# Gate, up and down products of each FFN in one block with the norms behind them

## What was changed

For each FFN one function, `gated_ffn`, replaces the two blocks: gate and up products, down products and the norm's tail stand in one block. One `Split` covers all 33 chunks, so the splitting loops run on over the border; the hidden rows' split waits for their gating product alone. Where there are two tiles, the down products go to banks 4 to 7, which the last gate and up chunk doesn't use; with four tiles, chunk 0 makes tiles 2 and 3 (banks 4 to 7) first and tiles 0 and 1 when the last banks have been read. `depth` is now the same for down products as for gate and up: one pair of buffers with four tiles, where it was two. The first half chunk of weights is split ahead of x. The tail of the norms takes its banks by `base`, and in the first FFN its small loads are issued at the start of the block. In the conv FFNs the buffers for hidden rows lie over two rows of the gains, which the tail uses as scratch afterwards.

```diff
-    def __init__(self, K, st, chunks, depth, rows=None):
-        self.K, self.first, self.rows = K, K.taken, rows
+    def __init__(self, K, st, chunks, depth, rows=None, over=None, bufs=None):
+        self.K, self.first, self.rows = K, K.taken, rows and (*rows, 0, None)[0:4] if rows and len(rows) == 2 else rows
         self.chunks, self.depth, self.nact, self.ndve = chunks, depth, 0, 0
         K.uniq += 1
         new = lambda name, *shape: st.enter_context(K.nc.sbuf_tensor(f"s{K.uniq}_{name}", [P, *shape], F32R))
-        self.hi, self.lo = new("w_high", 2 * depth, CH // 2), new("w_low", 2 * depth, CH // 2)
+        self.hi, self.lo = bufs or (new("w_high", 2 * depth, CH // 2), new("w_low", 2 * depth, CH // 2))
         if rows:
             tok = rows[0].shape[2]
-            self.xhi, self.xlo = new("x_high", 2 * depth, tok), new("x_low", 2 * depth, tok)
+            self.xhi, self.xlo = over or (new("x_high", 2 * depth, tok), new("x_low", 2 * depth, tok))
         self.half, self.high, self.low = K.free_sigs[11:14]
         for g in (self.half, self.high, self.low):
             g.base = g.n
         return c % self.depth * 2 + i
+    def act_half(self, act):
+
+        K = self.K
+        c, i = divmod(self.nact, 2)
+        n, b = self.first + c, self.at(c, i)
+        if i == 0:
+            act.wait_ge(K.landed[n % R], 16 * (n // R + 1))
+        if c >= self.depth:
+            act.wait_ge(*(K.used if i else self.half).at(c - self.depth + 1))
+        if self.rows and c >= self.rows[2]:
+            x, kts, first, made = self.rows
+            if made:
+                act.wait_ge(*made.at(c - first + 1))
+            K.nc.scalar.activation(self.xhi[:, b, :], x[:, kts[2 * (c - first) + i], :], ACT.Copy)
+        K.nc.scalar.activation(self.hi[:, b, :], self.source(c, i), ACT.Copy).then_inc(*self.high.up())
+        self.nact += 1
+
     def act(self, act, done):
+        while self.nact < 2 * min(done + self.depth + 1, self.chunks):
+            self.act_half(act)
+
+    def dve_half(self, dve):
+
         K = self.K
-        while self.nact < min(done + self.depth + 1, self.chunks):
-            c = self.nact
-            n = self.first + c
-            act.wait_ge(K.landed[n % R], 16 * (n // R + 1))
-            for i in range(2):
-                b = self.at(c, i)
-                if c >= self.depth:
-                    act.wait_ge(*(K.used if i else self.half).at(c - self.depth + 1))
-                if self.rows:
-                    x, kts = self.rows
-                    K.nc.scalar.activation(self.xhi[:, b, :], x[:, kts[2 * c + i], :], ACT.Copy)
-                K.nc.scalar.activation(self.hi[:, b, :], self.source(c, i), ACT.Copy).then_inc(*self.high.up())
-            self.nact += 1
+        c, i = divmod(self.ndve, 2)
+        b = self.at(c, i)
+        dve.wait_ge(*self.high.at(2 * c + i + 1))
+        if self.rows and c >= self.rows[2]:
+            x, kts, first, _ = self.rows
+            K.nc.vector.tensor_tensor(self.xlo[:, b, :], x[:, kts[2 * (c - first) + i], :], self.xhi[:, b, :],
+                                      ALU.subtract)
+        K.nc.vector.tensor_tensor(self.lo[:, b, :], self.source(c, i), self.hi[:, b, :], ALU.subtract)\
+            .then_inc(*self.low.up())
+        self.ndve += 1
     def dve(self, dve, done):
-        K = self.K
-        while self.ndve < min(done + self.depth + 1, self.chunks):
-            c = self.ndve
-            for i in range(2):
-                b = self.at(c, i)
-                dve.wait_ge(*self.high.at(2 * c + i + 1))
-                if self.rows:
-                    x, kts = self.rows
-                    K.nc.vector.tensor_tensor(self.xlo[:, b, :], x[:, kts[2 * c + i], :], self.xhi[:, b, :],
-                                              ALU.subtract)
-                K.nc.vector.tensor_tensor(self.lo[:, b, :], self.source(c, i), self.hi[:, b, :], ALU.subtract)\
-                    .then_inc(*self.low.up())
-            self.ndve += 1
-
+        while self.ndve < 2 * min(done + self.depth + 1, self.chunks):
+            self.dve_half(dve)
...
-def project_post_norm(K, st, hT, kts, x, out, n, cols, pairs, depth=2, loads=()):
+def post_norm(K, st, chunks, x, out, n, cols, pairs, loads=(), base=0):
 ...
-        extra = Modulation(K, pairs, len(kts) // 2, mod)
-        bank = lambda tt, q: K.ps[2 * tt + q]
+        extra = Modulation(K, pairs, chunks, mod, 4 - base)
+        bank = lambda tt, q: K.ps[base + 2 * tt + q]
+        spare = K.ps[7 - base]
...
-            pe.wait_ge(*K.load.at(16 * len(loads)))
-            nc.tensor.transpose(K.ps[7][:, 0:2 * KT], lines[:, :], K.ident[0:2 * KT, 0:2 * KT]).then_inc(*gained.up())
+            pe.wait_ge(*K.load.at(16 * (len(loads) + (2 if base else 0))))
+            nc.tensor.transpose(spare[:, 0:2 * KT], lines[:, :], K.ident[0:2 * KT, 0:2 * KT]).then_inc(*gained.up())
...
+    return tail, loads
+
+
+def project_post_norm(K, st, hT, kts, x, out, n, cols, pairs, depth=2, loads=()):
+
+    tail, loads = post_norm(K, st, len(kts) // 2, x, out, n, cols, pairs, loads)
     linear_rows(K, hT, kts, None, depth=depth, loads=loads, tail=tail)
...
-def passage(K, st, x, tts, gates, nxt, room):
+def passage(K, st, x, tts, gates, nxt, room, base=0):
...
-def conv_ffn(K, x, tts, hT, conv, gates, room, nxt=None):
-
+def conv_ffn(K, x, tts, hT, conv, gates, room, grow_at, nxt=None):
+
+    base = 0 if tts > TT else 4
+    K.uniq += 1
+    over = lambda depth, tok: [K.nc.alloc_sbuf_tensor_at(f"s{K.uniq}_hidden_{n}", [P, 2 * depth, tok], F32R,
+                                                         offset=grow_at + 4 * D * n) for n in range(2)]
     with ExitStack() as st:
         hid, = scratch(K, st, [P, FC // P, tts * P])
-        with ExitStack() as st2:
-            gated_hidden(K, st2, hT, hid, FC // 256, conv=conv)
-        linear_rows(K, hid, range(FC // P), None, tts=tts, tail=lambda s: passage(K, s, x, tts, gates, nxt, room))
+        gated_ffn(K, hT, hid, FC // 256, over, lambda s: passage(K, s, x, tts, gates, nxt, room, base), conv=conv, base=base)
...
-            with ExitStack() as st1:
-                late = norm_rows(K, st1, hb, 0)
-                gated_hidden(K, st1, a_cols, hid, FF // 256, late=late)
-            project_post_norm(K, st, hid, range(FF // P), hb, ha, 1, b_cols, 4)
+            tail, loads = post_norm(K, st, 3 * FF // 256, hb, ha, 1, b_cols, 4, base=4)
+            late = norm_rows(K, st, hb, 0, loads)
+            gated_ffn(K, a_cols, hid, FF // 256, lambda depth, tok: None, tail, late=late, base=4)
```

More of the change, by code:

```diff
@@ L464, in layer_norm @@
         K.v(dve, nc.vector.tensor_tensor(flat, flat, b, ALU.add))
-def gated_hidden(K, st, x, hid, chunks, conv=None, late=None):
+def gated_ffn(K, x, hid, chunks, over, tail, conv=None, late=None, base=0):
     nc = K.nc
     tok = x.shape[2]
-    seqs = tok // T
+    seqs, tts = tok // T, tok // P
+    depth = 1 if tok > T else 2
+    down = chunks
+    first = 2 * chunks
     side = x.rearrange("p k t -> p (k t)").rearrange("p (b s h t) -> p b s h t", b=2, s=2, h=2)
     centre, tapped, gated, free, xsplit, xlow = K.sig(6)
[L478 to L491, removed]
-                    for i in range(2):
-                        pe.wait_ge(*parts.low.at(4 * c + 2 * s + i + 1))
-                        b = parts.at(2 * c + s, i)
-                        for h in range(2):
[L496 to L520, removed]
@@ new lines, in gated_ffn, with bank, _, silu @@
+    with ExitStack() as st:
+        parts = Split(K, st, first + down, depth, (hid, range(first), first, free), over(depth, tok))
+        tail = tail(st)
+        K.uniq += 1
+        xhi, xlo = (st.enter_context(nc.sbuf_tensor(f"s{K.uniq}_x_{n}", [P, KT, tok], F32R)) for n in ("high", "low"))
+        def bank(c, s, h):
+            return K.ps[c % 2 * 4 + s * 2 + h][:, 0:tok]
+        read = tapped if conv else free
+        with K.begin() as block:
+            @block.tensor
+            def _(pe):
+                def products(c, i, tiles):
+                    b = parts.at(first + c, i)
+                    for tt in tiles:
+                        t = slice(tt * P, (tt + 1) * P)
+                        for h in range(2):
+                            n = slice(h * 512, (h + 1) * 512)
+                            for p, (xs, ws) in enumerate(((parts.xlo, parts.hi), (parts.xhi, parts.lo), (parts.xhi, parts.hi))):
+                                last = nc.tensor.matmul(K.ps[base + tt * 2 + h][:, :], xs[:, b, t], ws[:, b, n],
+                                                        start=(c == 0 and i == 0 and p == 0),
+                                                        stop=(c == down - 1 and i == 1 and p == 2))
+                    return last
+                for c in range(chunks):
+                    if c >= 2:
+                        pe.wait_ge(*read.at(c - 1))
+                    for s in range(2):
+                        for i in range(2):
```

(133 more changed lines are left out.)

## The computation

```python
def deepnorm_residual(x, sub, g, b):
    return layer_norm(DEEPNORM_ALPHA * x + sub, g, b)
...
def swiglu(x, w_gate, w_up, w_down):
    return (jax.nn.silu(x @ w_gate) * (x @ w_up)) @ w_down
...
            ffn = swiglu(h, ffn_w_gate[e], ffn_w_up[e], ffn_w_down[e])
...
        h = deepnorm_residual(h, ffn, ln_g[layer, 1], ln_b[layer, 1])
...
def conv_ffn(h, w_up, conv_w, conv_b, w_down):
    u = dwconv_centred(h @ w_up, conv_w, conv_b)
    a, g = jnp.split(u, 2, axis=-1)
    return (a * jax.nn.silu(g)) @ w_down
...
        x = x + g2 * rms_norm(conv_ffn(hx, ffn_w_up[l], ffn_conv_w[l], ffn_conv_b[l], ffn_w_down[l]),
                              norm_g[l, 3])
```

## Where the time went without the edit

| | before |
|---|---|
| time, median of 3 (lowest to highest) | 3216.32 us (3211.57 to 3219.78) |
| the profiled execution, its time and its span | 3223.3 us, 3221.5 us |
| busy: TensorE, its weight load, VectorE, ScalarE | 91%, 70%, 58%, 44% |
| gate and up products of the three FFNs, first to last start | 416.9 to 545.9, 2396.0 to 2649.0, 3004.4 to 3133.3 us |
| down products in the four-tile FFN, first to last start | 2664.3 to 2785.7 us, 528 products in 22 halves: 5.5 us a half |
| TensorE's wait for the first split, at the three starts | 5.3, 8.9 and 6.5 us |
| its other waits for a split in the four-tile gate and up products | 8.2 us in 9 waits |
| split of half a weight chunk, 128x1024: ScalarE, VectorE | 1.04, 1.22 us |
| split of one row tile of the hidden state, 128x512: ScalarE, VectorE | 0.62, 0.69 us |
| split of a quarter of x with four tiles, 128x1024: ScalarE, VectorE | 1.04, 1.22 us |
| mean granted TensorE clock over the span | 0.944 |

### Profiler output for the unedited kernel

How to read it: one execution, slowest core, us unless ns; L and a number is a source line. 1 busy time by engine, 2 the same in 40 slices (tenths; PEclk the granted TensorE clock), 3 DMA queues, 4 the chain that set the end, 5 groups by cost and what they waited for, 6 DMA issues and landing times. The chain is left out here.

```text
span 3221.5 us, 38728 instructions
## 1 busy us (share of the span) xinstructions
PE 2937.8 (91%) x15533; PEld 2270.3 (70%) x15533; DVE 1856.9 (58%) x2272; ACT 1409.2 (44%) x1799; POOL 13.5 (0%) x13
## 2 busy tenths in 40 slices
PE   6999899988799999999999989999779989799797
PEld 4799689777576676766766764448668767657796
DVE  3555454425688888888888830224444543345675
ACT  3221244324466676666666731223233333343554
POOL 0000000000000000000000000000000000000000
PEclk9999799999799999999999989899689999899898
DMA  4400364643799999989989973110012222201352
GB/s 158 144 1 1 138 228 171 262 144 132 275 361 345 351 342 346 347 339 345 350 334 352 359 277 94 62 53 4 14 61 92 92 92 79 78 35 40 120 182 79
DMA packets 94030, 585.86 MB, mean 182 GB/s; under 512 B 20400, under 2 KB 21504, under 8 KB 24480
## 3 DMA queue, kind: packets, MB, share of 16 engines
q1 hardware_dynamic: 91888, 580.26, 48.5%
q10 hardware_dynamic: 1968, 3.14, 0.3%
HBM read 582.31 MB, written 1.05 MB: 181 GB/s over the span
## 5 line engine op out<-in xcount | busy, mean ns | idle before, releaser
L2000 DVE TENSOR_TENSOR s_w_low<-weight_ring,s_w_high 128x2048 fp32r<-128x2048 f32 x336 | 759.7, 2289 | 127.0 <-ACT s_w_high L1939 123.2
L1939 ACT ACTIVATE s_w_high<-weight_ring 128x2048 fp32r<-128x2048 f32 x336 | 630.0, 1909 | 130.3 <-PE bank L1920 107.7
L254 DVE TENSOR_TENSOR s_w_low<-weight_ring,s_w_high 128x1024 fp32r<-128x1024 f32 x238 | 289.3, 1221 | 195.4 <-ACT s_w_high L239 195.2
L239 ACT ACTIVATE s_w_high<-weight_ring 128x1024 fp32r<-128x1024 f32 x238 | 249.5, 1051 | 282.9 <-PE bank L502 282.9
L502 PE MATMUL bank<-s_x_high,s_w_low 128*128 128x256 f32 (+1 forms) x1056 | 341.0, 323 | 28.9 <-DVE s_w_low L254 28.9
L1920 PE MATMUL bank<-s_w_high,s_x_low 128*96 128x512 f32 x896 | 356.4, 398 | 7.6 <-DVE s_w_low L2000 7.6
L1920 PE MATMUL bank<-s_w_high,s_x_high 128*96 128x512 f32 x896 | 356.8, 398 | 0.0
L1920 PE MATMUL bank<-s_w_low,s_x_high 128*96 128x512 f32 x896 | 354.4, 396 | 0.0
L502 PE MATMUL bank<-s_x_low,s_w_high 128*128 128x256 f32 (+1 forms) x1056 | 339.4, 321 | 0.0
L502 PE MATMUL bank<-s_x_high,s_w_high 128*128 128x256 f32 (+1 forms) x1056 | 339.2, 321 | 0.0
L356 PE MATMUL bank<-s_w_high,s_x_low 128*128 128x512 f32 x544 | 220.5, 405 | 59.8 <-DVE s_w_low L254 59.8
(11 more groups left out here) (468 smaller groups left out, 4164.8 us busy)
## 6 DMA issues: line engine op xcount, KB each, us to landing
weight_ring<-moe_w SPq DMA_DIRECT2D x336, 1024.0 KB, 6.7
weight_ring<-ada_w SPq DMA_DIRECT2D x48, 1024.0 KB, 6.1
weight_ring<-ffn_up SPq DMA_DIRECT2D x44, 1024.0 KB, 4.8
weight_ring<-ffn_w_in SPq DMA_DIRECT2D x22, 1024.0 KB, 4.9
weight_ring<-ffn_down SPq DMA_DIRECT2D x22, 1024.0 KB, 4.8
weight_ring<-ffn_w_down SPq DMA_DIRECT2D x11, 1024.0 KB, 4.8
weight_ring<-w_rkv_cols SPq DMA_DIRECT2D x8, 1024.0 KB, 8.3
weight_ring<-moba_qk SPq DMA_DIRECT2D x8, 1024.0 KB, 9.7
```

The source lines that it names most:

```text
L239: K.nc.scalar.activation(self.hi[:, b, :], self.source(c, i), ACT.Copy).then_inc(*self.high.up())
L254: K.nc.vector.tensor_tensor(self.lo[:, b, :], self.source(c, i), self.hi[:, b, :], ALU.subtract)\
L1939: nc.scalar.activation(halves(whi, kind, n, i), raw(kind, n, i), ACT.Copy).then_inc(S["high"].h, 1)
L2000: V.tensor_tensor(halves(wlo, kind, n, i), raw(kind, n, i), halves(whi, kind, n, i), ALU.subtract)\
```

## Timing with the edit

The kernel now needs 1.0% less time.

| | before | after |
|---|---|---|
| median of 7 (lowest to highest) | 3216.43 us (3211.47 to 3224.74) | 3187.2 us (3177.69 to 3197.07) |
| ratio, 95% interval | | 0.9897 (0.9881 to 0.9912) |
| span of the profiled execution | 3221.5 us | 3185.4 us |
| busy: TensorE, its weight load, VectorE, ScalarE | 91%, 70%, 58%, 44% | 92%, 71%, 58%, 44% |
| mean granted TensorE clock | 0.944 | 0.952 |

The account below looks back on a forecast made before the run. The prediction took TensorE to bound the three FFNs, idling mainly at their starts and borders. Gains of 7.5 + 13 + 8 + 7 = 35 us, less 3 for second-order waits, gave 3184 us, range 3172 to 3202.

Parts of the forecast that it names:

- First and third FFN: Borders from gate and up to down products: gap and slow restart should go, saving about 7.5 and 13 us.
- the slow clock behind it: After a border gap, TensorE's clock is lower for most of 6 us, costing roughly 2.7 us more.
- Four-tile FFN: Border to its down products: TensorE idles some 7 us instead of 14.9, saving 8 us.
- early tiles: Four-tile border: TensorE fills 5.5 us with them while the last banks' passes end some 11 us after the last up product.
- second-order waits: Whole kernel: 3 us taken off the 35 us sum of gains.
- The starts: Start of each FFN: weights split ahead of x, TensorE starts 3.6 us sooner with four tiles, 1.7 with two; 7 together.
- The strongest way to the other side: Four-tile down products lose second buffer pair: 22 down halves wait 2 us each, 44 us lost, 3225 us; chance of slower 0.03.

## Review

### Why the prediction was right, and where one of its terms was not

**The outcome and its main cause.** The forecast was 3184 us, with a range of 3172 to 3202; the kernel took 3187.2 us where the one before took 3216.43. The main cause is what was argued: TensorE no longer stands idle where gate and up products give way to down products, and no longer restarts at the lower clock behind that. With only the splitting across the border undone, in the same single block with the same buffers and the same start, the kernel took 3222.3 us, as much as the kernel before (ratio 1.001), with 3.9, 14.5 and 10.0 us of waits back at the borders, a granted clock of 0.60 and 0.58 in the 6 us behind the last two, and the three FFNs 5.5, 12.2 and 12.5 us longer. It keeps the earlier starts (5.8 us), and also the slower products told of below, which cost some 8 us.

**First and third FFN: 7.5 and 13 us forecast.** The two traces show 7.9 and 12.6 us less from first gate to last down product; with the splitting stopped at the border again, the two FFNs took 5.5 and 12.5 us more. The forecast counted the gap and 2.7 us for the slow clock behind it, and both went: TensorE has no gap over 0.3 us left at these borders, and a clock of 1.00. In the third FFN the gap shrank by 10.6 us, the down products took 1.2 us less and the gate and up products 0.9. The 2.7 us counted for the slow clock are there too: the 1.2 us, and 264 x 5.6 ns = 1.5 us by which the down products were slowed in another way (below).

**Four-tile FFN: 8 us forecast, 12.2 found when it is undone.** This term was mis-sized. It said that TensorE would still idle some 7 us of 14.9, and gave nothing for the clock. TensorE idled 4.8 us, in pieces of 3.3, 0.8 and 0.8 with products between them, and the clock stayed at 1.00. The forecast freed the last banks some 11 us after the last up product, which is the sum of its passes (1.7 + 3.1 + 5.9 us); less the 5.5 us of early tiles, that leaves 5.5 us of idling and not 7. In the trace the tap passes ended 9.8 us after that product. Against the kernel with the splitting stopped at the border, which waited 15.2 us in its down products, that is 10.4 us of idling; the other 1.8 us of the 12.2 go with the slow clock behind its gap (0.60). The clock is not sure: in two other kernels, which differ from this one in addresses alone, the same three waits left it at 0.64 over 8 us and at 0.78 over 6 us. The Trainium skill, "TensorE: Matmul & The Clock Gate", in its Part 1 on the clock gate, has an idle TensorE fall back to the half-rate level; the windows behind the long gaps (0.54 to 0.65) agree with it.

**What the prediction did not have at all: slower products.** In both conv FFNs the 512-column products went from 227 ns from start to start to 231 to 238, because the new allocation put their two operands at different addresses modulo 512 bytes (the remainder of the start address divided by 512). That ate more than half of the gain of the four-tile FFN, where the two traces show only 4.7 us less: its gate and up stretch took 3.7 us more, and 528 down products at 5.6 ns each took 3.0 us more. The kernel before with 1120 unused bytes ahead of its split x showed the same slow products and 3.8 us more for that stretch. With the operands put back at equal addresses and nothing else changed, the products were back at 227 ns and the two conv FFNs took 5.2 us less (in the four-tile down products the lower clock behind the border took the gain back in that execution); the kernel's median, 3188.3 us, didn't show it. The forecast's deduction of 3 us for second-order waits happened to cover a part of this cost, which is of another kind: that is luck.

**The starts: 7 us forecast, 5.8 found.** TensorE's wait fell from 5.3, 8.9 and 6.5 to 3.9, 5.6 and 5.1 us. The 3.6 us forecast for the start with four tiles were near the 3.1 found, the 1.7 us with two tiles near 1.4 and 1.3. It now waits for the first low part of x (the input of the gate and up products), whose two passes follow those of the weights on the same engines.

**The strongest way to the other side did not happen.** If it went badly, one pair of buffers in the four-tile down products was to cost 2 us in each of the 22 half chunks of weights. Past the border there was no wait for a split at all: the two that are left, 1.5 us together, are in chunk 0 and the first half behind it. A half takes TensorE 5.5 us and its split 3.6, with neither centre nor tap passes in between.

**Why the split of the sum matters.** The total came out 3 us from the forecast (its terms add up to 35.5, written as 35, less 3). But the four-tile term was 4 us too small and a cost of some 8 us (3.7 + 3.0 + 1.5, by stretches) was missing; these, the 3 us taken off and 1.2 us too much for the starts nearly cancelled. The total alone would have hidden them.

### What to carry to other kernels

Where the splitting engines have slack and TensorE doesn't, let the preparation loop run over the border between two products and give the second one banks that the first doesn't use at its end: it saves the gap and the slow clock behind it. If the banks aren't all free, begin with those that are; short pieces of work inside a gap may keep the clock up as well (they did in one of three traces). After moving tiles, count product starts in a fixed window at full clock before and after: a busy share of 100% hides a product that takes 2 to 3% longer. An estimate from a product's rate also needs the engine that feeds it: products made 3% faster in a stretch that waits for its splits gave back 2.9 us of it as waits.

### What the runs showed of the hardware

fp32r products of 128x128 by 512 columns, with a weight load for each, followed each other at 226 to 227 ns while both operands started at equal addresses modulo 512 bytes in the partition, whichever (0, 192 or 384 modulo 512). With the two 96 bytes apart (modulo 512) they stood 231, 231 and 238 ns apart by kind, with 128 bytes apart 228 to 241 (mean 232.4). The difference was switched on and off by allocation alone, without adding, removing or reordering an instruction. Only these two distances and equality were tried: that 512 is the period, and which part of TensorE's reading collides, are not shown. Nor is equality shown to be enough. In the mixture of experts, untouched, products over 96 tokens stand 231.6 ns apart in the mean in both kernels, with tiles 384 bytes apart; the quarter of them whose two operands start at equal addresses modulo 512 stand 231.2 ns apart in the kernel before, the other three quarters 231.0 to 232.1. So the rule holds for the weight loads of 128 columns that were tried, and what slows those of 96 is open. With 256 columns in the third FFN the mean did not move: 120.0 ns from 3010 to 3100 us both at equal addresses and in the kernel after, where single spacings run from 116 to 125.

The Trainium skill, "TensorE: Matmul & The Clock Gate", in "Step-by-step: what each phase is for", says that TensorE reads its moving operand and the weights being loaded through two ports of their own, so that loading the next weights takes no read bandwidth from the running product. The runs with equal addresses are what one would see by that. At unequal addresses the same pair of instructions took 2 to 3% longer (233.3 against 226.9 ns), so here the two are independent only as far as their addresses allow it, if it is they that collide; the measurement decides.
